# Attention probabilities turned by SP's transposing DMAs in place of TensorE's transposes

**Profile.** The page is one execution under the profiler, slowest core; times in us unless marked ns, Lnnn a source line. Parts: engine busy times, 40 slices in busy tenths (PEclk is TensorE's granted clock), DMA queues, the critical chain, the costliest instruction groups (busy, mean ns, idle before and its releaser), DMA issues.

```text
span 1070.4 us, 17597 instructions; the slowest of 8 cores (1059.2 to 1070.4 us)
## 1 busy us (share of the span) xinstructions
PE 965.4 (90%) x4837; PEld 457.2 (43%) x4837; DVE 446.9 (42%) x720; ACT 388.9 (36%) x748; POOL 455.2 (43%) x462
## 2 busy tenths in 40 slices
PE   3787786879989899589999999999999999999995
PEld 1233452344444354344444444444444444444443
DVE  3656536433654836765444322312121212222345
ACT  2555434435536345374575212111111111111342
POOL 1635125618267275548861365333333332323210
PEclk9898898989989999689999999999999999999998
DMA  8998840164030022205003550006100300000124
GB/s 197 238 211 168 140 80 0 37 210 80 20 139 1 1 81 79 40 2 150 9 2 58 102 117 2 1 1 119 40 1 5 75 1 1 1 1 1 79 80 158
DMA packets 17318, 72.94 MB, mean 68 GB/s; under 512 B 2640, under 2 KB 4816, under 8 KB 13136
## 3 DMA queue, kind: packets, MB, share of 16 engines
q0 software_dynamic: 5184, 32.70, 17.1%
q1 hardware_dynamic: 12048, 39.13, 11.2%
HBM read 89.85 MB, written 14.68 MB: 98 GB/s over the span
## 4 chain that ended last, share of the span: by engine, by line
PE 80%; DVE 7%; issue 5%; ACT 4%; DMA 3%; POOL 1%; DVEq 0%; ACTq 0%; SPq 0%; POOLq 0%
PE psum L367 31%; PE psum L753 19%; PE psum L690 5%; PE psum L708 5%; PE psum L382 3%; PE psum L610 3%; PE psum L356 2%; PE psum L532 2%; PE psum L805 2%; PE psum L483 2%; DVE sb_scr L1218 1%; PE psum L421 1%; DMA sb_wreg<-w_in 1%; DVE sb_scr L1249 1%; DVE sb_scr L1396 1%
## 5 line engine op out<-in xcount | busy, mean ns | idle before, releaser
L367 PE MATMUL psum<-sb_scr,sb_wreg 128*128 128x512 bf16 x1264 | 299.4, 391 | 14.6 <-DVE sb_scr L1218 4.0
L1386 DVE TENSOR_TENSOR sb_xt<-sb_xt,psum 128x512 f32<-128x512 f32 x184 | 124.1, 685 | 315.8 <-PE psum L753 284.3
L1885 POOL TENSOR_TENSOR sb_scr<-sb_scr 128x512 bf16<-128x512 f32 x128 | 132.5, 1040 | 254.7 <-ACT sb_scr L1172 254.7
L1172 ACT ACTIVATE sb_scr<-psum 128x512 f32<-128x512 f32 x128 | 76.4, 597 | 348.5 <-PE psum L367 327.3
L367 PEld LDWEIGHTS psum<-sb_scr,sb_wreg 128*128 128x128 bf16 x1264 | 125.2, 100 | 171.7 <-issue 35.3
L753 PE MATMUL psum<-sb_scr,sb_wreg 128*128 128x512 bf16 x736 | 162.6, 379 | 0.2
L1680 POOL TENSOR_TENSOR sb_scr<-sb_xt 128x512 bf16<-128x512 f32 (+1 forms) x84 | 88.9, 1080 | 74.7 <-PE psum L356 64.5
L1218 DVE SCALAR_TENSOR_TENSOR sb_scr<-sb_xt,sb_gains,psum 128x512 bf16<-128x512 f32 x128 | 86.9, 742 | 65.9 <-ACT psum L844 65.9
L753 PEld LDWEIGHTS psum<-sb_scr,sb_wreg 128*128 128x128 bf16 x736 | 72.0, 98 | 87.3 <-issue 1.6
L356 PE MATMUL psum<-sb_scr,sb_ones 128*128 128x512 bf16 (+1 forms) x120 | 42.2, 409 | 27.6 <-POOL sb_scr L1680 12.1
L690 PE MATMUL psum<-sb_wreg,sb_scr 128*128 128x512 bf16 x256 | 60.1, 387 | 6.7 <-DVE sb_scr L1218 6.3
(11 more groups left out here) (155 smaller groups left out, 1120.9 us busy)
## 6 DMA issues: line engine op xcount, KB each, us to landing
sb_wreg<-w_ff POOLq DMA_DIRECT2D x12, 1024.0 KB, 12.0
sb_xt<-xp SPq DMA_DIRECT2D x16, 512.0 KB, 8.8
sb_xt<-x SPq DMA_DIRECT2D x16, 512.0 KB, 10.8
y<-sb_xt SPq DMA_DIRECT2D x16, 512.0 KB, 3.0
sb_scr<-w_ff POOLq DMA_DIRECT2D x4, 1024.0 KB, 17.8
sb_wreg<-w_in POOLq DMA_DIRECT2D x3, 1024.0 KB, 28.4
sb_wreg<-w_in POOLq DMA_DIRECT2D x4, 512.0 KB, 9.4
sb_wreg<-w_xk POOLq DMA_DIRECT2D x2, 1024.0 KB, 19.2
```

What stands on the lines that cost most here:

```text
L367: ins = pe.matmul(bank[b], w[:, kc, c0:c0 + 128], src[:, kc, :], start=(kc == 0), stop=(kc == 7))
L1172: a.activation(out=rtmp[i % 3], in_=bank[b], func=AF.Relu).then_inc(s_relu, 1)
L1386: v.tensor_tensor(x[:, dc, :], x[:, dc, :], bank[b], ALU.add).then_inc(s_res, 1)
L1885: p.tensor_tensor(uT[c % 2][:, fc, :], r, r, ALU.mult).then_inc(s_u, 1)
```

**Old kernel.**

- time, median of 3 runs: 1065.95 us (1062.96 to 1066.38)
- profiled execution: 1071.96 us; span of its slowest core 1070.4 us
- spans of the eight cores: 1059.2 to 1070.4 us
- PE busy: 965.4 us, 90% of the span
- PE's share of the chain that ended last: 80%
- ACT, DVE, POOL busy: 36%, 42%, 43%

**Computes.**

```python
hq = rmsnorm(x, norm_x_g)
xq = einsum('bsd,dhe->bshe', hq, w_xq)            # 4 heads of 256
scores = einsum('bshe,bmhe->bhsm', xq, xk) * 256 ** -0.5
probs = softmax(scores, axis=-1)                  # over 256 memory tokens
att = einsum('bhsm,bmhe->bshe', probs, xv)
x = x + einsum('bshe,hed->bsd', att, w_xo)
```

**Patch.** PE's transposes and ACT's copies of the attention go. SP issues 8 transposing DMAs of 128x128 for each n, from `pn` to `PT`, each after the head of `pn` that it reads; one semaphore for each n counts them. On SP they stand in program order among its other DMAs: the fourth set of tile 0 behind the reload of a spilled tile of x. ACT's normalisation waits for the DMAs that read its buffer before. In each tile the last scores move one X block ahead, and the last tile begins with two feed-forward blocks.

```diff
-        s_pt = sem("probs_T")
+        s_pt = [sem(f"probs_T{i}") for i in range(4)]
...
-            def att_T(a, n, name):
-                k = 4 * a + n
-                b = take(("T", a, n), name, (s_pt, k + 1))
-                for j in range(8):
-                    h, mc = divmod(j, 2)
-                    pe.wait_ge(s_pn, 4 * k + h + 1)
-                    ins = pe.transpose(bank_bf[b][:, 128 * j:128 * j + 128], pn[k % 2][:, h, 128 * mc:128 * mc + 128], ident[:])
-                ins.then_inc(full[b], 1)
-
             def att_out(a, dc):
                 b = take(("X4", a, dc), "X", (s_res, res_x(a, dc)))
-                pe.wait_ge(s_pt, 4 * a + 4)
+                for n in range(4):
+                    pe.wait_ge(s_pt[n], 128 * a + 128)
...
-                    att_scores(a + 1, 0, "S", (0,))
-                    att_T(a, 3, "X")
-                    att_scores(a + 1, 0, "S", (1,))
-                    for piece in ("X0", "X1", "S1", "X2", "T0", "X3", "S2", "X4", "T1", "X5", "S3", "X6", "T2", "X7"):
+                    att_scores(a + 1, 0, "S")
+                    for piece in ("X0", "X1", "S1", "X2", "X3", "S2", "X4", "S3", "X5", "X6", "X7"):
...
-                    att_T(3, 3, "X")
+                    ff1(0, 0, "F0")
+                    ff1(0, 1, "F0")
                     for k in range(8):
-                        ff1(0, k, "F0")
+                        if k < 6:
+                            ff1(0, k + 2, "F0")
                         att_out(3, k)
...
                 if k >= 2:
-                    wait_full(("T", (k - 2) // 4, (k - 2) % 4))
+                    a.wait_ge(s_pt[(k - 2) % 4], 128 * ((k - 2) // 4) + 128)
...
-                a.copy(PT[at % 2][:, :, 128 * n:128 * n + 128],
-                       bank_bf[b].rearrange("p (j t) -> p j t", j=8)).then_inc(s_pt, 1)
...
+            def transposes(a, n):
+                k = 4 * a + n
+                if n == 0:
+                    if a >= 2:
+                        wait_full(("X4", a - 2, 7))
+                    else:
+                        s.wait_ge(s_ke, 2 * 7 + 2)
+                        s.wait_ge(s_qe, 16)
+                for j in range(8):
+                    h, mc = divmod(j, 2)
+                    s.wait_ge(s_pn, 4 * k + h + 1)
+                    s.dma_start_transpose(out=PT[a % 2][:, j, 128 * n:128 * n + 128],
+                                          in_=pn[k % 2][:, h, 128 * mc:128 * mc + 128]).then_inc(s_pt[n], 16)
+
+            for n in range(3):
+                transposes(0, n)
             wait_full(("out", 3, 7))
             for c in range(4):
                 s.dma_start(out=xt[:, 3, 2 * c:2 * c + 2, :], in_=xs_d[:, 2 * c:2 * c + 2, :]).then_inc(x_in[3][c], 16)
+            transposes(0, 3)
+            for a in range(1, 4):
+                for n in range(4):
+                    transposes(a, n)
```

More of the change, by code:

```diff
@@ L723, in pe_prog @@
             updates(3, 1)
-            att_T(0, 0, "L2")
             chain(3, 1, "L01")
             o_sums(3, 0)
-            att_T(0, 1, "L2")
             o_sums(3, 1)
@@ L732, in pe_prog @@
                 out_proj(3, dc, "LO")
-            att_T(0, 2, "LO")
             att_scores(0, 3, "L01")
@@ L766, in pe_prog @@
                             att_scores(a + 1, k, "S")
-                        elif piece[0] == "T":
-                            att_T(a + 1, k, "X")
                         else:
@@ L1138, in act_prog @@
                 states_bf(3, 1, n)
-            att_T(0, 0)
             o_square(3, 1)
@@ L1142, in act_prog @@
             o_rms(3)
-            att_T(0, 1)
             rs("X1")
@@ L1146, in act_prog @@
             att_norm(0, 2)
-            att_T(0, 2)
             att_exp(0, 3)
@@ L1150, in act_prog @@
             for at in range(4):
-                att_T(at, 3)
                 if at < 3:
@@ L1156, in act_prog @@
                     att_exp(at + 1, 1)
-                    att_T(at + 1, 0)
                     att_norm(at + 1, 1)
                     att_exp(at + 1, 2)
-                    att_T(at + 1, 1)
                     att_norm(at + 1, 2)
                     att_exp(at + 1, 3)
-                    att_T(at + 1, 2)
                     att_norm(at + 1, 3)
@@ L1614, in dve_prog @@
                     att_rden(a + 1, 2)
+                    att_max(a + 1, 3)
                     att_resid(a, 5)
-                    att_max(a + 1, 3)
                     att_resid(a, 6)
@@ L1873, in pool_prog @@
             load_ff(5)
-            wait_full(("T", 3, 3))
+            p.wait_ge(s_pt[3], 512)
             load_ff(6)
```

**Estimate beforehand.** The prediction took TensorE (PE) to bound the attention stage. Transposes saved, waits in tiles 1 to 3, tile 0's wait and slow matmuls summed as -7.2 + 13 + 13.4 + 5.6 = about +25 us: 1090 us, range 1060 to 1135.

**Outcome.** The edit cost 8.1% of the run time.

The changed kernel takes 1153.28 us (median of 4 runs), against 1066.16 us for the kernel before on the same chip. The ratio is 1.081, 95% interval 1.078 to 1.083: 86 us slower, outside the range that was forecast.

What follows compares the result with a forecast made beforehand.

Steps and rivals of the forecast that it cites:

- Direction and place: Attention stage: PE waits for transposing DMAs before output blocks, most in tile 0; about +25 us net, slower given 0.78.
- What leaves PE's path, 7.2 us: Attention stage: eight transposes hold PE 0.45 us a set; sixteen sets take 7.2 us off PE's path.
- One set of eight, 8.5 us from the first head to the last landing: Eight transposing DMAs of a set: 8.5 us, estimated between 2 to 3 us fully overlapped and 15 one at a time.
- Every fourth set is on the path: Of the 128 DMAs issued on SP, only each tile's last set delays PE, which has 8.6 us of other blocks first.
- the 4.3 us forecast: PE's wait in each of tiles 1 to 3: 4.4 + 8.5 - 8.6 = 4.3 us, 13 us in all.
- The first tile, 13.4 us: Tile 0: x reloads, 8.4 us to landing, go first on SP's queue; PE waits 8.4 + 8.5 - 3.5 = 13.4 us.
- The last tile, priced like the middle ones: Tile 3: PE's wait before output blocks taken as 4.3 us, the same as in tiles 1 and 2.
- Slow matmuls after a wait, 5.6 us: PE after each of four waits: eight matmuls take 3.13 us in place of 1.73, adding 5.6 us in all.

**Why the prediction was wrong.**

The main cause: SP is busy for 1.19 us with each transposing DMA, so that a tile's 32 take 41 us at one every 1.27 us, while PE has about 28 us of work for a tile. The attention of a middle tile went from 30.3 to 48.0 us, and PE stood still for 92.9 us before the first output blocks of the four tiles. Going from eight transposing DMAs a set to one, with the loads moved in both kernels, gave back 71 us; copying in place of transposing, at 0.54 us of SP each, gave back 49 us. A second, smaller cause is large loads under way at the same time: moving them away from the first and last tile gave back 19 us, net of about 9 us that they then cost in the second.

- **Direction and place: right.** The prediction said that PE would come to wait for the transposing DMAs before the first output block of each tile, that the first tile would be worst, and that this outweighs what PE saves. It did: 33.2 us in the first tile.
- **What leaves PE's path, 7.2 us: right, a little low.** A middle tile holds 28.0 us of PE's work in place of 30.3 us, 2.3 us less a tile; the forecast was 1.8. PE's busy time fell by 7.7 us, but that it is so close to 7.2 is luck: about 6 us of slower matmuls after the waits are in it. With one transposing DMA a set and the loads moved, the kernel ran 3 us faster than before, with one 7.1 us wait left in it.
- **One set of eight, 8.5 us from the first head to the last landing: too small.** Measured in the third tile: seven intervals of 1.27 us from the first issue to the last, 2.28 us to the landing and 0.24 us to PE, 11.4 us. The prediction took the middle between full overlap and none, for want of a row. Both halves of that picture were off: the landings overlap fully, and the issues not at all.
- **"Every fourth set is on the path": the step that failed.** It priced the last set as if SP were free when the set became ready. With 41 us of issues SP is free for only 6.3 us of a middle tile, at its start, where PE's own wait holds back the first set; from there to the last set it runs behind. In the third tile the last scores were done at about 587, by the old timing the first head would have been ready 4.4 us after the maximum's start, at 591.7, and the last set's first issue came at 602.8, behind the issues of the sets before it. These 11 us of backlog, and the 3 us from the point above, make the 4.3 us forecast into 18.2 to 18.5 us in the middle tiles. With half of the transposing DMAs, 20 us of issues a tile, the same step with the measured sizes gives about 2.1 us (4.4, three intervals of 1.24, 2.3 and 0.2, less 8.5), and 2.6 us were measured: without the backlog the step holds. The sum of all issues should have been held against PE's work per tile before any latency was worked out.
- **The first tile, 13.4 us: the place right, the size and the working off.** The prediction took 8.4 us for the reload of x ahead of the set. SP spent only 2.9 us on issuing the reload, and the set's first issue came 0.9 us after PE ran out of work. What was long was the rest: 9.8 us from the first issue to the last, and 22.2 us from there to the landing, beside the reload and two weight loads. The wait was 33.2 us; with the loads moved it was 9.4 us. How much of this is the queue behind the reload, and how much the sharing with the weight loads, was not tried.
- **The last tile, priced like the middle ones: too small.** It waited 23.0 us. Weight loads alone, with none on SP's queue, drew one landing out to 17.2 us, and the last set's softmax waited for the buffer; with these loads moved the wait was 15.6 us.
- **Slow matmuls after a wait, 5.6 us: right.** The granted clock stood at 0.50, which is 1.2 GHz, in stretches where PE had no matmul, and the first 16 matmuls after a wait took 5.05 to 5.16 us in place of 3.62; about 1.5 us for each of four waits, 6 in all. The forecast took 3.13 us, up to a modelled end, against 1.73 from start to start; from start to start it was 2.92, which gives 4.8 us for four. The slow stretches were longer than that row showed, and the two errors nearly cancel.

With the measured sizes the sum comes out: 92.9 us of waits, plus about 6 us of slow matmuls, less 7 to 10 us of transposes and the short waits that they caused, is 89 to 92 us; 86 were measured. The rest, 3 to 6 us, was not traced.

The Trainium skill, "Advanced Engine Details and Errata", section "X-Bar Transpose (TRN2)", says that transposing DMAs are as fast as regular ones. For these small pieces the rows differ: 1.19 us of SP against 0.54 us for the same piece copied plainly, and 2.3 against 1.8 us to the landing; the measurement decides. "DMA: Bandwidth & Descriptors" in the same skill advises under "Rules for kernel authors" to coalesce transfers, because one under 64 KB pays mostly overhead; with 32 KB pieces this case agrees: turning 1 MB a tile held SP for 41 us, reloading 2 MB of x in four DMAs for 2.9 us.

**What to carry to other kernels.**

Before moving work to a queue, multiply the number of issues by the time of one and hold the product against the work of the engine that waits for it, stage by stage: here 41 us of issues against 28 us of matmuls. Only if the queue has room left does it make sense to ask about the latency of the last piece. A queue that serves short, urgent transfers should also have no large load ahead of it or beside it at that moment; moving a load away from one tile can put it on the next.

**What the runs showed of the hardware that was not expected.**

- A transposing DMA of a 128x128 bf16 piece within SBUF held SP for 1.19 us (median of 128, smallest 1.10; 1.10 too where only one was issued in each set), a plain copy of the same piece for 0.54 us. The issue limits, not the transfer: in the middle tiles the DMA engines were 13% busy while PE waited.
- A landing of 2.2 to 2.3 us rose to 20 us and more (28.6 at most) where 4 MB of loads were under way, even for a single transposing DMA in a set (20.8 us). Weight loads from POOL's queue alone drew a landing on SP's queue out to 17.2 us.
